# Reordering gates, residuals and the last gating in the feed-forward loop of a hybrid mLSTM block

**Trace summary.** The page is one execution under the profiler, slowest core; times in us unless marked ns, Lnnn a source line. Parts: engine busy times, 40 slices in busy tenths (PEclk is TensorE's granted clock), DMA queues, the critical chain, the costliest instruction groups (busy, mean ns, idle before and its releaser), DMA issues.

```text
span 790.9 us, 16927 instructions; the slowest of 8 cores (770.8 to 790.9 us)
## 1 busy us (share of the span) xinstructions
PE 727.1 (92%) x5368; PEld 685.7 (87%) x5368; DVE 526.1 (67%) x999; ACT 431.0 (54%) x918; POOL 373.8 (47%) x360
## 2 busy tenths in 40 slices
PE   3779999999999779999999999999999898899994
PEld 3778999999988669988999999999989697798893
DVE  3477876332386856457654675458658669999995
ACT  4588644444635455646565465646634265666652
POOL 1026256554153415046324434137446477899992
PEclk8789999999999989999999999999999988999998
DMA  8977446646134756361344444353484555678740
GB/s 252 291 242 210 137 163 206 194 159 197 48 109 37 77 185 128 93 143 63 99 143 76 126 129 125 91 124 106 139 237 163 175 186 194 245 246 263 258 167 28
DMA packets 37783, 123.60 MB, mean 156 GB/s; under 512 B 4476, under 2 KB 8752, under 8 KB 37696
## 3 DMA queue, kind: packets, MB, share of 16 engines
q1 hardware_dynamic: 37088, 120.83, 52.2%
q0 software_dynamic: 544, 1.65, 0.9%
q10 hardware_dynamic: 64, 0.03, 0.0%
HBM read 121.94 MB, written 0.56 MB: 155 GB/s over the span
## 4 chain that ended last, share of the span: by engine, by line
PE 57%; DVE 15%; issue 13%; DMA 7%; ACT 5%; POOL 2%; DVEq 1%; ACTq 1%; SPq 0%; POOLq 0%
PE ps L581 16%; PE ps L583 15%; PE ps L582 15%; DMA w_raw<-in_wts 5%; PE ps L756 3%; DMA a_bc<-a_rows 2%; POOL w_lo L1820 2%; ACT w_hi L955 1%; DVE cv_a L1743 1%; DVE cv_b L1743 1%; PE ps L767 1%; DVE w_lo L1279 1%; PE ps L740 1%; DVE k_t L1441 1%; PE ps L768 1%
## 5 line engine op out<-in xcount | busy, mean ns | idle before, releaser
L1820 POOL TENSOR_TENSOR w_lo<-w_raw,w_hi 128x256 fp32r<-128x256 f32 x252 | 220.4, 906 | 278.2 <-ACT w_hi L955 278.2
L581 PE MATMUL ps<-h_hi,w_hi 128*128 128x256 f32 (+2 forms) x640 | 200.6, 313 | 1.1 <-POOL w_lo L1820 1.1
L582 PE MATMUL ps<-h_lo,w_hi 128*128 128x256 f32 (+2 forms) x640 | 196.2, 306 | 0.0
L583 PE MATMUL ps<-h_hi,w_lo 128*128 128x256 f32 (+2 forms) x640 | 196.1, 306 | 0.0
L955 ACT CAST w_hi<-w_raw 128x1024 fp32r<-128x1024 f32 x110 | 114.5, 1047 | 41.9 <-DMA w_raw<-in_wts 26.6
L581 PEld LDWEIGHTS ps<-h_hi,w_hi 128*128 128x128 f32 x640 | 121.8, 190 | 7.5 <-issue 1.4
L582 PEld LDWEIGHTS ps<-h_lo,w_hi 128*128 128x128 f32 x640 | 121.8, 190 | 5.5
L583 PEld LDWEIGHTS ps<-h_hi,w_lo 128*128 128x128 f32 x640 | 121.6, 190 | 5.7
L1279 DVE TENSOR_TENSOR w_lo<-w_raw,w_hi 128x1024 fp32r<-128x1024 f32 x47 | 61.2, 1303 | 43.5 <-ACT w_hi L955 42.5
L962 ACT ACTIVATE w_raw<-w_raw,cs 128x128 f32<-128x128 f32 x256 | 78.4, 392 | 4.1 <-DMA w_raw<-in_wts 4.1
L581 PE MATMUL ps<-w_hi,h_hi 128*128 128x256 f32 x240 | 67.8, 283 | 0.0
(11 more groups left out here) (297 smaller groups left out, 1792.4 us busy)
## 6 DMA issues: line engine op xcount, KB each, us to landing
w_raw<-in_wts SPq DMA_DIRECT2D x179, 512.0 KB, 5.2
f_raw<-in_wts SPq DMA_DIRECT2D x32, 512.0 KB, 5.6
x_in<-in_x SPq DMA_DIRECT2D x4, 512.0 KB, 8.2
x_in<-in_x SPq DMA_DIRECT2D x1, 2048.0 KB, 11.1
m_bc<-m_rows SPq DMA_DIRECT2D x16, 128.0 KB, 10.3
a_bc<-a_rows SPq DMA_DIRECT2D x16, 128.0 KB, 13.5
x_in<-in_ctx SPq DMA_DIRECT2D x1, 1024.0 KB, 7.7
x_win<-in_x POOLq DMA_DIRECT2D x1, 1024.0 KB, 8.9
```

The source lines that it names most:

```text
L581: mm(dst, s_hi, m_hi, start=first, stop=False)
L582: mm(dst, s_hi, m_lo, start=False, stop=False)
L583: return mm(dst, s_lo, m_hi, start=False, stop=last)
L1820: ins = gp.tensor_tensor(slots(n)[1][:, part], gates_raw(n)[:, part], slots(n)[0][:, part].bitcast(F32), ALU.subtract)
```

**Starting point.**

| | before |
|---|---|
| median of 3 runs | 794.78 us |
| lowest and highest of them | 793.48 and 853.68 us |
| profiled execution, time | 792.48 us |
| its span, slowest core (core 7) | 790.9 us |
| spans of the 8 cores | 770.8 to 790.9 us |
| PE busy | 727.1 us (92%) |
| DVE busy | 526.1 us (67%) |
| ACT busy | 431.0 us (54%) |
| POOL busy | 373.8 us (47%) |
| granted PE clock, 664 to 688 us | 0.93 |
| granted PE clock, 688 to 777 us | 1.00 |
| PE busy, 724.70 to 761.40 us (36.70 us) | 35.42 us |
| DVE, POOL, ACT busy in the same stretch | 35.45, 34.01, 23.38 us |
| turns of the gates start at | 725.45, 737.72, 750.01, 762.29, 774.55 us |

**Reference program.**

```python
def _conv_ffn(h, w_up, conv_w, conv_b, w_down, rows):
    u = h @ w_up                                   # 1024 -> 2 * 2816
    a, g = u[..., :FF_HIDDEN], u[..., FF_HIDDEN:]
    a = _conv2d_3x3(a, conv_w, conv_b, rows)       # depthwise, 16 rows of 64
    return (jax.nn.gelu(a, approximate=True) * g) @ w_down
...
        hx = _modulate(x, norm2_g[l], mod_x[:, 3], mod_x[:, 4])
        x = x + mod_x[:, 5] * _conv_ffn(hx, w_up[l], ff_conv_w[l], ff_conv_b[l], w_down[l], rows)
    return _rmsnorm(x, final_g)
```

**Modification.** Four pieces of order change; no work is added or taken away. TensorE turns a pair's gates behind both down products. ScalarE makes the first high part of a tile's three ahead of u's rounding. VectorE gates the tile last but one ahead of the last convolution, and the residual of its u goes into that convolution as in the other tiles. GpSimd, ahead of a residual whose predecessor in the order of tiles is VectorE's, waits until that one is done (only for tiles behind the first down tile).

```diff
@@ tensor engine
             for p in range(1, FT // 2):
                 gate_pair(p)
                 down(2 * p - 2)
+                down(2 * p - 1)
                 turn_gates(p)
-                down(2 * p - 1)
                 if p + 1 < FT // 2:
                     hidden_tiles(2 * p + 2)
                     hidden_tiles(2 * p + 3)
@@ scalar engine
             for f in range(FT):
+                hi_split(n)
                 u_round(f)
-                hi_split(n)
                 hi_split(n + 1)
@@ vector engine
             for f in range(FT):
-                if f == FT - 2:
-                    grid_conv(f + 1)
                 gated(f)
-                if f + 2 < FT:
+                if f + 1 < FT:
                     grid_conv(f + 1, f)
                 else:
                     u_low(f)
@@ gpsimd, lo_split
                 pool.wait_ge(hi_ready, n + 1)
+                if n > TILE["d", 0] and not LO_POOL[n - 1]:
+                    pool.wait_ge(*lo_done(n - 1))
```

**Estimate beforehand.** The prediction took the supply of residuals, with GpSimd and VectorE taking turns, to bound the feed-forward loop. Its terms, 2.5 - 0.5, made about 2 us gained; it forecast 792.5 us, with a range of 788.5 to 796.5.

**After the run.** Faster: a run takes 0.8% less time than it did.

Over 19 runs each, the kernel after takes 785.98 us in the median (lowest 783.76), the kernel before 792.75 us (lowest 787.16); the ratio is 0.992, with a 95% interval of 0.9904 to 0.9937. Executions in which one die ran at a lower granted clock are left out of all ratios, but not of the medians. The gain is about 6.3 us, and clear; the forecast was 2.3 us.

What follows compares the result with a forecast made beforehand.

Steps and rivals of the forecast that it cites:

- The two engines take turns, 5.8 us per tile and a handover, 5.95 to 6.0 after the change: Feed-forward loop: GpSimd's and VectorE's residuals alternate; a shorter handover saves 0.15 us per tile, 2 to 3 us in all.
- the sum: The forecast's total over the feed-forward loop and the kernel's end: 2.5 - 0.5, about 2 us gained.
- The new wait only puts VectorE first: Feed-forward loop: GpSimd's wait for VectorE's residual changes their order but does not remove the 5.8 us per tile.
- The turn moved gives hardly anything of its own: Feed-forward loop: turning gates later removes 6.6 us of TensorE waits, but this gain mostly coincides with that from the residuals.
- The turn 1.4 us later stretches each pair: Rival, feed-forward loop: VectorE's gating waits, stretching each pair some 0.5 us, to about 799 us; no separate chance given.
- The end loses nothing to 0.7 us: Kernel's end: the last convolution starts 0.5 to 0.9 us later and the last down product waits: nothing to 0.7 us lost.

**Why the prediction was wrong: it read one core's rhythm and missed how the core got into it.**

**The main cause.** The kernel before was slow because VectorE lost its turn to GpSimd once, on three of eight cores: its residual took 7.5 us instead of 2.8, and those cores then stayed in a slower rhythm, 6.14 us per tile instead of 5.74. They needed 162.6 to 165.0 us from the second norm to the end, the others 152.0 to 152.8, and the slowest core is the time. The change ends the lost turns: no core of it has a residual over 3.3 us. How a lost turn sets the rhythm was seen within one core: with the last tile but one gated ahead as the only change, its steps from gating to gating were 5.71 to 5.79 us up to a residual of 7.59 us at 726.5 us, and 6.10 to 6.17 us behind it, at a granted clock of 1.00 throughout. With nothing changed but the order of one high part and u's rounding on ScalarE, the lost turns were gone as well, and the kernel took 781.39 us, ratio 0.986. With the two pieces that do not touch the order of residuals made one at a time, 4 and 6 of 8 cores lost a turn and the ratios were 1.003 and 1.001. In the kernel before and these two together, 13 of 24 cores lost a turn; in the two kernels with the high part ahead and no wait, none of 16. What differs is a gap: with the high part ahead GpSimd stood still for 0.20 us or more at each of the 288 ends at which VectorE waited; in the three kernels without it 311 ends had no gap, and at 13 of them VectorE was passed.

**"The two engines take turns, 5.8 us per tile and a handover, 5.95 to 6.0 after the change."** Right but for a small rest. The measured rhythm of the changed kernel is 6.02 us on every core, 0.12 us under that of the slowest core before; over the 16 tiles measured that is 1.9 us, and the forecast had 2 to 3. On the turns themselves the Trainium skill, "SBUF — State Buffer", section "Who interferes with whom", says that a VectorE instruction with two SBUF inputs contends with a GpSimd instruction that reads SBUF, and that the one issued first blocks the other for its whole length. The trace agrees for one pair of instructions: 1.22 us alone, 2.8 to 3.2 behind GpSimd. It doesn't agree for a row of them: VectorE's residual was issued at 658.81 us and GpSimd's next at 660.53, and GpSimd's went first, twice; here the measurement decides.

**The step that failed** is the sum's silent premise that the 12.27 us per pair of the slowest core were the loop's own rhythm from the start. ScalarE's waits for the gating, from 620 us on in the kernel before, were on view: 35.7 us in 21 waits, the longest 5.8; the mean is 1.7. The 5.8 was ScalarE's share of the lost turn, which cost the core about 4.7 us (7.51 less 2.85), and no term of the sum had it. With it the sum closes: 4.7, 1.9 and 0.5 at the end make 7.1 us of the 7.8 by which the slowest core's stretch from the second norm fell (164.7 to 156.9 us). The spans of the eight cores, 770.8 to 790.9 us in one execution, were in the table too and were not asked why. A smaller part of the error is the starting point: the 794.78 us from which the forecast of 792.5 was counted were the median of three runs, and over 19 the kernel before took 792.75 us.

**"The new wait only puts VectorE first."** It does more, and worse. It takes GpSimd's residuals off the path of VectorE's, which keeps the turn, but it holds every core at 6.02 us, and the five cores that had 5.74 us lost about 4 us each. With all of the change but this wait, all eight cores ran at 5.74 us and the lowest time was 779.48 us, against 783.76 with it. On dies whose four cores had a granted clock of 0.95 or more, the slowest core took 778.4 us in the median without the wait, 783.1 us with the whole change, 782.3 us with the wait alone and 787.7 us before. So the wait alone has the rhythm and about the gain of the whole change; its ratio (0.9985, interval 0.9951 to 1.0019) doesn't show that, for in three of its four executions two cores were at a lower clock.

**"The turn moved gives hardly anything of its own."** Right in the outcome: the ratio was 1.003 (0.9995 to 1.0057) with this piece alone. But the waits of 6.6 us that it was to remove shrank only to 2.8 to 4.4 us on the slow cores, and no gain came with it.

**"The turn 1.4 us later stretches each pair."** It didn't: behind the first tile of the loop VectorE waited for the turn once, 0.25 us. It did so at the end too, 2.25 us, once.

**"The end loses nothing to 0.7 us."** About right at one clock, and wrong in sign for the slowest core. From the end of the last convolution but one to the end, the kernel after took 16.7 to 17.3 us. Before, it took 15.9 to 16.3 us on three cores and 17.2 to 17.5 on five; the five are those on which TensorE's clock fell. On core 7 the last down product followed the one before it at once, and the granted clock was 0.51 from 780 to 783 us, about the level of 1.2 GHz; its matmuls started 0.43 us apart. On core 0 the clock was 1.00 in the same work, and they started 0.23 us apart. After, on core 1, TensorE stood still 2.1 us between the two products, the clock was 1.00, and they started 0.23 us apart. So the end as changed costs about 0.8 us at one clock, and the slowest core still gained 0.5 us because its clock didn't fall there; the forecast had no term for the clock. The 0.8 us comes only with GpSimd's wait: with the other three pieces and without it, the stretch took 15.8 to 16.1 us on the four cores at full clock.

**What stays open.** Why GpSimd won at one end and VectorE at another that looks the same: the three cores that lost and the five that won had VectorE's start at the same 5.33 us behind GpSimd's, to 0.01 us. And why cores at a granted clock of 0.81 fell to about 6.5 us per tile without a lost turn: two with GpSimd's wait made once only, and two with the wait alone.

**What to carry to other kernels.**

Where a program is the same on all cores and the time is that of the slowest, compare a slow core's trace with a fast one's before summing anything: one instruction of three times its usual length can set a rhythm for the rest of a loop. When VectorE and GpSimd both work through SBUF, leave GpSimd a small gap at the point where VectorE's instruction must get in (here by the order of what feeds it), for GpSimd instructions that are ready one behind the other can pass VectorE's, and once in a loop is enough; a semaphore between the two also helps, but sets them strictly one behind the other in every round. And when a wait list has a longest wait of three times its mean, look that one up.

**What the runs showed that I had not expected.**

- A VectorE instruction already waiting can be passed by two GpSimd instructions that start after it: 7.51 to 7.59 us on 13 of 24 cores, against at most 3.3 elsewhere in the loop.
- A loop of four engines keeps the rhythm that it was pushed into: 5.74, 6.02 and 6.14 us per tile, each mean over 16 tiles the same within 0.01 us on all cores of its kind in the kernels before and after.
- Cutting 2 to 5 us of waits from the busiest engine (TensorE, 92%) by the later turn of the gates moved nothing, while swapping two short instructions of ScalarE (54%) moved 1.4%.
- The granted clock of TensorE fell to 0.5 in the last down products on five of eight cores that did the same work, and cost each of them some 1.5 us.
